# A two-layer decoder trunk: chunk 1 converted in halves, value copies ahead of the scan, and the first two expert chunks swapped in their places

### What is the reference?

```python
for i in range(DEPTH):                                     # DEPTH = 2
    h = x @ w_in[i]
    q_g, k_g, v_g, r_g, a_g, q_d, k_d, v_d, gate_in = jnp.split(h, SPLIT_POINTS, axis=-1)
    log_a = jax.nn.log_sigmoid(a_g @ w_alpha_up[i] + b_alpha[i]) / GLA_TAU
    o = gla_chunked(q_g, k_g, v_g, log_a)                  # reshaped to 4 heads
    o = o * lax.rsqrt(jnp.mean(jnp.square(o), axis=-1, keepdims=True) + RMS_EPS) * gla_norm[i]
    y_gla = (o * jax.nn.silu(r_g)) @ w_gla_o[i]
    y_att = dilated_branch(q_d, k_d, v_d, positions) @ w_att_o[i]
    g_gla, g_att = jnp.split(jax.nn.sigmoid(gate_in), N_BRANCH, axis=-1)
    mix = (g_gla * y_gla + g_att * y_att) @ w_out[i]
    x = layer_norm(DN_ALPHA * x + mix, ln1_g[i], ln1_b[i])
    y_moe = grouped_moe(x, w_router, b_router, w_e_gate[i], w_e_up[i], w_e_down[i])
    x = layer_norm(DN_ALPHA * x + y_moe, ln2_g[i], ln2_b[i])   # 16 experts of 1024 x 1024 x 3
```

### Which lines change?

The expert chunks 0 and 1 exchange places and fetch order: chunk 0 is fetched first into the ring's first place ("spare"), chunk 1 into "early" once the front's last products are done. Chunk 11, the first to be fetched behind a use, then follows chunk 0 in its place, no longer chunk 1. In the front, chunk 1 is loaded in two transfers of 1 MB and its high and low parts are made in two halves of four row blocks each; TensorE waits for both. ScalarE copies v00 and v01 out ahead of its wait for the scan, and makes chunk 5's high part before it copies v10 and v11.

```diff
--- before.py
+++ after.py
@@ -67,8 +67,8 @@
 
 RING = ["spare", "area0", "area1", "r0", "r1", "r2", "r3", "r4", "r5"]
 NORM_AT = 40
-FETCHED_FIRST = list(range(1, len(RING) + 1)) + [0, len(RING) + 1]
-PLACE = ["early"] + RING + ["late"]
+FETCHED_FIRST = [0] + list(range(2, len(RING) + 1)) + [1, len(RING) + 1]
+PLACE = RING[:1] + ["early"] + RING[1:] + ["late"]
 while len(PLACE) < PASS_CHUNKS:
     PLACE.append(RING[(len(PLACE) - 2) % len(RING)])
 PLACE[-1] = "r2"
@@ -192,8 +192,8 @@
 
 ACT_PLAN = Plan(
     [("xT00", 1), ("xT10", 1), ("x_hi", 1)]
-    + [("aT", 1), ("z0", 2), ("z1", 2), ("soft", 3), ("decay", 3)]
-    + [(f"v{c}{t}", 1) for c in range(2) for t in range(TT)] + [(f"r{j}", 1) for j in range(4)]
+    + [("aT", 1), ("z0", 2), ("z1", 2), ("soft", 3), ("v00", 1), ("v01", 1), ("decay", 3), ("v10", 1), ("v11", 1)]
+     + [(f"r{j}", 1) for j in range(4)]
     + [("ksn0", 1), ("ksn1", 1)] + [(f"sq{b}", 2) for b in range(4)] + [("rms", 1), ("on0", 4), ("alpha_x", 1)]
     + [(f"raw{i}", 5) for i in range(4)] + [("o_hi", 1)] + [(f"raw{i}", 5) for i in range(4, 12)] + [(f"vd{g}{t}", 1) for g in range(GROUPS) for t in range(TT)]
     + [s for i in range(17) for s in
@@ -235,7 +235,7 @@
 PRODUCTS = ((0, 0), (0, 1), (1, 0))
 
 
-HIGH_HALVES, LOW_HALVES = (18, 19, 20), (17, 18, 19, 20)
+HIGH_HALVES, LOW_HALVES = (1, 18, 19, 20), (1, 17, 18, 19, 20)
 
 
 def first_halves(which, layer, c):
@@ -386,6 +386,7 @@
         const_landed, positions_landed = sem("const_landed"), sem("positions_landed")
         router_landed = sem("router_landed")
         first_rows = sem("first_rows_of_chunk0")
+        chunk1_rows = sem("first_rows_of_chunk1")
         small_landed = sem("small_landed")
         ln1_landed = sem("ln1_landed")
         ln2_landed = sem("ln2_landed")
@@ -535,6 +536,9 @@
                     if c == 0:
                         sp.dma_start(staged(c)[:, 0:4, :], src[:, 0:4, :]).then_inc(first_rows, 16)
                         sp.dma_start(staged(c)[:, 4:8, :], src[:, 4:8, :]).then_inc(landed[0], 16)
+                    elif c == 1:
+                        sp.dma_start(staged(c)[:, 0:4, :], src[:, 0:4, :]).then_inc(chunk1_rows, 16)
+                        sp.dma_start(staged(c)[:, 4:8, :], src[:, 4:8, :]).then_inc(landed[1], 16)
                     else:
                         sp.dma_start(staged(c, width), src).then_inc(landed[c % STAGES], 16)
                     if layer == 0:
@@ -1071,7 +1075,11 @@
 
                 def high_half(c, half):
 
-                    act.wait_ge(landed[c % STAGES], front_loads + (c // STAGES + 1) * 16)
+                    if c == 1 and half == 0:
+                        act.wait_ge(weights_used, place_left(passes, f"r{STAGES + c}"))
+                        act.wait_ge(chunk1_rows, (layer + 1) * 16)
+                    else:
+                        act.wait_ge(landed[c % STAGES], front_loads + (c // STAGES + 1) * 16)
                     act.wait_ge(chunk_done, before + (c + 1))
                     ks = slice(4 * half, 4 * half + 4)
                     act.activation(parts(c)[:, 0, ks, :], staged(c)[:, ks, :], ACT.Copy, scale=W_SCALE)\
@@ -1086,7 +1094,8 @@
                 act.wait_ge(act_done, A("xT10"))
                 act.wait_ge(dve_done, D("xT11"))
                 act.activation(xT[:, :, 0, :], x_f32, ACT.Copy, scale=X_SCALE).then_inc(act_done, 1)
-                high(1)
+                high_half(1, 0)
+                high_half(1, 1)
                 high(2)
                 act.wait_ge(*Pn("a"))
                 act.activation(aT, bank[0:RANK, 2, 0:TOK], ACT.Copy, scale=UNSCALE).then_inc(act_done, 1)
@@ -1105,18 +1114,24 @@
                     act.wait_ge(const_landed, 16)
                 act.activation(lb, lb, ACT.Ln, bias=ones[:, 0:1]).then_inc(act_done, 1)
 
+                def values_out(c, t):
+
+                    name = f"v{c}{t}"
+                    act.wait_ge(*Pn(name))
+                    act.activation(v_g[:, t, c * 512:(c + 1) * 512], bank[:, BANK[name], :], ACT.Copy,
+                                   scale=UNSCALE).then_inc(act_done, 1)
+
+                values_out(0, 0)
+                values_out(0, 1)
                 act.wait_ge(dve_done, D("scan"))
                 act.activation(q_t, lb, ACT.Exp, scale=1.0 / TAU).then_inc(act_done, 1)
                 act.activation(k_t, lb, ACT.Exp, scale=-1.0 / TAU).then_inc(act_done, 1)
                 act.activation(zb, zb, ACT.Exp, scale=1.0 / TAU).then_inc(act_done, 1)
                 high(4)
-                for c in range(2):
-                    for t in range(TT):
-                        name = f"v{c}{t}"
-                        act.wait_ge(*Pn(name))
-                        act.activation(v_g[:, t, c * 512:(c + 1) * 512], bank[:, BANK[name], :], ACT.Copy,
-                                       scale=UNSCALE).then_inc(act_done, 1)
-                    high(5 + c)
+                high(5)
+                values_out(1, 0)
+                values_out(1, 1)
+                high(6)
                 for j in range(4):
                     act.wait_ge(*Pn(f"r{j}"))
                     act.activation(oT[:, 2 * j:2 * j + 2, :], halves(BANK[f"r{j}"]), ACT.Silu, scale=UNSCALE)\
@@ -1329,7 +1344,8 @@
                     V.tensor_copy(x_f32[:, 4:8, t * P:(t + 1) * P], quads(4 + t)).then_inc(dve_done, 1)
                 dve.wait_ge(act_done, A("x_hi"))
                 low_part((xT[:, :, 0, :], xT[:, :, 1, :]), x_f32, X_SCALE)
-                low(dve, before, 1)
+                low_half(dve, layer, 1, 0)
+                low_half(dve, layer, 1, 1)
                 low(dve, before, 2)
                 dve.wait_ge(small_landed, (layer + 1) * SMALL)
                 V.tensor_scalar(w_a16[:, 0, :, :], w_a[:, :, :], W_SCALE, None, ALU.mult).then_inc(dve_done, 1)
```

### What does the profiler show before the change?

The page is one execution under the profiler, slowest core; times in us unless marked ns, Lnnn a source line. Parts: engine busy times, 40 slices in busy tenths (PEclk is TensorE's granted clock), DMA queues, the critical chain, the costliest instruction groups (busy, mean ns, idle before and its releaser), DMA issues.

```text
span 1595.5 us, 21225 instructions
## 1 busy us (share of the span) xinstructions
PE 1470.8 (92%) x9214; PEld 812.9 (51%) x9214; DVE 543.6 (34%) x718; ACT 465.1 (29%) x577; POOL 2.3 (0%) x7
## 2 busy tenths in 40 slices
PE   7899999999999989889698999999999999898895
PEld 6478678754333323333275785886444343333331
DVE  3639756640111011011236487567401111011002
ACT  2758755430000000000037587563300000000000
POOL 0000000000000000000000000000000000000000
PEclk9999999999999999999989999999999999999998
DMA  9444644969999999999945266448799999999994
GB/s 331 145 160 161 213 164 157 368 246 420 428 428 426 427 428 428 427 428 427 384 158 178 88 211 211 159 171 331 279 428 428 427 426 427 430 426 427 427 429 189
DMA packets 88221, 512.35 MB, mean 321 GB/s; under 512 B 13200, under 2 KB 13456, under 8 KB 63296
## 3 DMA queue, kind: packets, MB, share of 16 engines
q1 hardware_dynamic: 87552, 508.88, 78.9%
q10 hardware_dynamic: 576, 2.10, 0.4%
HBM read 509.92 MB, written 1.05 MB: 320 GB/s over the span
## 4 chain that ended last, share of the span: by engine, by line
PE 69%; DMA 20%; DVE 4%; ACT 4%; issue 2%; SPq 0%; DVEq 0%; ACTq 0%
PE bank L990 29%; PE bank L656 19%; DMA ring<-in_w_e_gate 10%; PE bank L672 7%; DMA area<-in_w_e_gate 5%; DMA ring<-in_w_e_down 4%; PE bank L977 3%; PE bank L625 3%; PE bank L951 2%; ACT ring L1070 2%; PE bank L851 1%; PE bank L716 1%; DMA ring<-in_w_in 1%; PE bank L881 1%; ACT area L1154 1%
## 5 line engine op out<-in xcount | busy, mean ns | idle before, releaser
L990 PE MATMUL bank<-ring,area 128*64 128x512 f32 x1952 | 434.3, 597 | 37.8 <-DMA ring<-in_w_e_down 17.9
L990 PEld LDWEIGHTS bank<-ring,area 128*64 128x64 f32 x1952 | 137.6, 137 | 311.8 <-issue 257.3
L656 PE MATMUL bank<-xT,ring 128*128 128x256 f16 x2496 | 280.8, 274 | 6.0 <-ACT area L1154 2.5
L656 PEld LDWEIGHTS bank<-xT,ring 128*128 128x128 f16 x2496 | 242.4, 98 | 40.4 <-issue 7.0
L454 DVE SCALAR_TENSOR_TENSOR ring<-ring 128x4096 f16<-128x4096 f32 x38 | 167.9, 4424 | 90.7 <-ACT ring L1070 90.6
L1699 DVE TENSOR_TENSOR area<-bank,area 128x512 f32<-128x512 f32 x32 | 22.1, 692 | 463.4 <-PE bank L990 463.4
L990 PE MATMUL bank<-area 128*64 128x512 f32 x736 | 164.7, 595 | 14.8 <-DMA area<-in_w_e_down 5.0
L1070 ACT ACTIVATE ring<-ring 128x4096 f16<-128x4096 f32 x40 | 144.4, 3613 | 21.1 <-PE bank L656 12.1
L1685 DVE TENSOR_TENSOR x_nat<-x_nat,bank 128x512 f32<-128x512 f32 x64 | 41.4, 683 | 263.1 <-PE bank L977 263.1
L672 PE MATMUL bank<-ring,xT 128*128 128x512 f16 x480 | 109.8, 392 | 11.7 <-ACT area L1117 11.4
L990 PEld LDWEIGHTS bank<-area 128*64 128x64 f32 x736 | 52.0, 137 | 118.0 <-issue 96.0
(11 more groups left out here) (188 smaller groups left out, 1037.2 us busy)
## 6 DMA issues: line engine op xcount, KB each, us to landing
ring<-in_w_e_down SPq DMA_DIRECT2D x42, 2048.0 KB, 32.5
ring<-in_w_e_gate SPq DMA_DIRECT2D x40, 2048.0 KB, 33.3
ring<-in_w_e_up SPq DMA_DIRECT2D x40, 2048.0 KB, 32.2
ring<-in_w_in SPq DMA_DIRECT2D x36, 2048.0 KB, 7.8
area<-in_w_e_gate SPq DMA_DIRECT2D x18, 2048.0 KB, 31.1
area<-in_w_e_up SPq DMA_DIRECT2D x14, 2048.0 KB, 24.9
area<-in_w_e_down SPq DMA_DIRECT2D x14, 2048.0 KB, 36.6
spare<-in_w_e_up SPq DMA_DIRECT2D x10, 2048.0 KB, 38.0
```

Of the source, the lines that this page charges most:

```text
L656: mm = pe.matmul(bank[:, b, half * TOK:(half + 1) * TOK], w[:, wi, k, col:col + P], rhs[:, k, xi, :], start=(k == 0 and n == 0), stop=(k = ...
L990: mm = pe.matmul(bank[n * SLOTS:(n + 1) * SLOTS, b, :], lhs(k), weights(c, kk)[:, n * 512:(n + 1) * 512], start=(k == 0), stop=(k == KT - 1))
```

### How long did it take before?

| | before |
|---|---|
| median of 3 runs | 1596.8 us (1595.85 to 1597.87) |
| profiled execution | 1597.26 us, span 1595.5 us |
| PE busy | 1470.8 us (92%) |
| DVE busy | 543.6 us (34%) |
| ACT busy | 465.1 us (29%) |
| chain that ended last | PE 69%, DMA 20%, DVE 4%, ACT 4%, issue 2% |
| DMA | 512.35 MB, mean 321 GB/s |

### What happened to the run time?

The edit saved 0.55% of the run time.

The changed kernel takes 1589.25 us (median of 5 runs, 1584.89 to 1589.74) against 1596.8 us (1595.85 to 1597.87): the ratio is 0.9945, interval 0.9931 to 0.9959. That is 7.55 us less by the medians, 8.8 us less by the ratio. Measured again on another chip (in the last experiment) it took 1587.12 us against 1598.1 us, ratio 0.9931.

A forecast was written before the change was run, and what follows sets the result against it. At layer starts TensorE's chain through ScalarE and VectorE bounds the kernel, in the expert stage the weight stream. Gains of 3.8 + 4.1 + 1.6 = 9.5 us off 1596.8 us gave 1587.3 us, range 1583.5 to 1591.5 us.

The forecast's parts named there:

- second and third term: Front, both layers: value products' bank wait goes, 4.1 us net; expert stages: first ring refill leaves sooner, 1.6 us.
- the first term: Layer 0's start: halves end TensorE's 2.23 us idle for chunk 1 and its slow matmuls, gaining 3.8 us.
- The price in clock: Ahead of the r products: some 3.8 us of new idle lowers the clock, taking back 2 us per layer.
- The step that failed: Layer 0, chunk 1: converting in halves saves 2.2 us of idle plus 1.6 us of matmul time, 3.8 us.
- The first link: Layer 0: halves overlap ScalarE's 3.6 us with VectorE's 4.43 us, bringing chunk 1 about 4 us forward.
- The forecast's picture: Layer 0's start: TensorE no longer waits for chunk 1, whose 96 matmuls take 10.64 instead of 12.25 us.

The follow-up runs named there:

- the last experiment: The whole change with chunk 1 whole again, and the whole change again, on one chip: 1588.13 us and 1587.12 us against 1598.1 us for the kernel before.

### Why the time came out as forecast, and which term of the sum did not

The forecast was 1587.3 us, 9.5 us less than before, from three terms: 3.8 us for converting chunk 1 in halves, 4.1 us net for ScalarE's new order, 1.6 us for the exchange of the expert chunks. The measured median is 1589.25 us, 7.55 us less (8.8 us by the ratio 0.9945). The mechanisms of the second and third term are what the runs show. But the total is close partly by luck: the first term came to nothing, and the other two measured more than forecast (5.75 and 2.6 us, with intervals that hold the forecast too).

**The main cause is ScalarE's order.** TensorE's fourth value product waited 5.11 us in layer 0 and 6.31 us in layer 1 for a PSUM bank whose contents ScalarE copied out only behind the scan, the exponentials and a weight conversion. With the first two value products (v00 and v01) copied out ahead of the scan the wait is gone (all four products in one piece of 20.88 us), and TensorE waits for chunk 4's low part, which VectorE makes, instead. From the start of the product z of the decay inputs to the start of the next products, r, it now takes 26.91 instead of 30.99 us in layer 0 (66.46 - 39.55 against 72.68 - 41.69) and 28.11 instead of 31.67 us in layer 1. That is 4.1 and 3.6 us, close to the forecast 4.3 and 3.8 us. With this reordering alone on the kernel before, the ratio was 0.9964 (0.9950 to 0.9977), 5.75 us; the forecast, 4.1 us net, lies inside that interval.

**The price in clock was real, but not fixed.** The forecast took back 2 us per layer because an idle of some 4 us ahead of the r products would be followed by the half clock. In the profile of the changed kernel that cost 2.6 and 2.0 us (23.73 and 23.09 us for 192 matmuls that take 21.12 us at a granted clock of 1.00; the first 4 us of them in layer 0 came at 0.50). With dummy matmuls filling this idle time they took 21.12 us in both layers: without the idle the price is not paid. The kernel as a whole was not seen to be faster for it (ratio to before 0.9953 against 0.9945). Over the eight such stretches of the four profiles with the new order and no filling the r products took from 21.13 to 23.74 us, 22.8 us in the mean, so the price is 1.7 us on average. The Trainium skill, page "TensorE: Matmul & The Clock Gate", section "HAM oscillation — how this bites in real kernels", says that a long enough wait between bursts lowers the clock and that the next burst starts slow. The traces agree where the price is paid, behind waits of 3.91 and 5.11 us; r products of 21.13 and 21.14 us behind waits of 3.42 and 2.56 us show that it is not paid every time.

**The exchange of the expert chunks was undersized.** The reasoning was right: only the first refill of the ring leaves 3.5 us earlier, the second still waits for chunk 2, so the gain is not a chunk's 3.5 us but what the first transfer used to stick out over the second's issue. That was taken as 0.8 us per layer, from a transfer of 4.9 us counted from its issue. The expert stage is 1.48 us shorter (430.70 us in the mean of ten stages against 432.18 us in six, no overlap); with this part alone the ratio was 0.9984 (0.9975 to 0.9993), 2.6 us. The size was missed because the first refill landed only 7.8 us behind its issue. When the second was issued, 1.05 of its 2.10 MB were still to come, 2.5 us at 427 GB/s, of which 1.0 us comes back because the weight stream is fuller in the 10 us afterwards (3.97 against 3.56 MB).

**The step that failed is the one on the halves.** It said: TensorE stands idle 2.23 us for chunk 1 and its 96 matmuls then take 12.25 instead of 10.64 us, so converting the chunk in halves gains 3.8 us. With the halves alone on the kernel before the ratio was 1.0000 (0.9991 to 1.0009), so they gain at most 1.4 us. The first link held: chunk 1's low part was done at 21.48 to 22.47 us in the four profiles with the halves against 26.02 us before, about 4 us forward. What failed is that this is worth 3.8 us to TensorE every time. The idle and the 12.25 us were read as properties of the program, and they are only one form that the first 40 us take. In layer 0 of the seven profiles of changed kernels and the one of before, the same 64 q products, which stand ahead of chunk 1's, took 14.05 us four times and 15.46 to 16.04 us four times, with and without the halves. In the kernel with only the expert chunks exchanged, which converts chunk 1 whole, they took 16.02 us, the wait for the chunk was 0.26 us, and the 96 matmuls ran in 10.64 us. So with slow q products little of the idle is there to be gained. The forecast's picture came true in one profile, that of the kernel with the dummy matmuls: q products of 14.05 us, no wait, 10.64 us, and the next product 4.3 us earlier than before (34.02 against 38.35 us); but there a slow stretch lay in the value products, 22.36 us instead of 20.88 us. A gain at the layer's start is also given back later: with all three parts the r products started at 66.75 us and took 23.64 us, with the halves left out they started at 68.78 us and took 21.14 us, and the first expert matmul came at 345.90 and 345.70 us.

One thing stays open: why nothing of the halves reaches the end in the median. In the single profile of the kernel with the halves alone the first expert matmul of layer 0 came 2.8 us earlier than before, but 1.9 us of that are scatter, as a kernel whose front was not changed had it 1.9 us earlier too. The remaining 0.95 us lies within the interval of at most 1.4 us. That profile lost 1.6 us again in layer 1 to a slow gather (5.47 against 3.84 us); whether other executions lose it in the same way was not tried.

### What carries over to other kernels?

When an engine waits for a buffer, look at the order of the engine that empties it: a copy that depends on nothing but finished data was standing behind a wait for a scan, and moving it ahead was worth about 6 us of 1597 (3.7 to 8.0 us). Then size the gain by the next limit (here chunk 4's conversion), not by the wait that goes. And before an idle gap and the slow matmuls behind it are counted as a gain, see in a second profile of the same kernel whether they are there each time.

### What did the runs show of the hardware that was not expected?

Stretches at half rate move about between kernels whose instructions there are the same. TensorE's first 64 matmuls of a layer's weight products (q) are the same in all kernels, and in layer 0 they ran in 14.05 us or in 15.46 to 16.04 us. In the slow cases the first of them came at about half rate. Windows of this line alone in the changed kernel:

```profile
10.00:11.00 1.00, 1.00 (x3) 0.82 (x4) 1.00 1.05 391
11.00:12.00 1.00, 1.00 (x3) 0.76 (x3) 1.00 1.05 387
...
16.00:17.00 1.00, 1.00 (x6) 0.88 (x5) 1.00 1.06 387
```

Three matmuls started in 1 us, later six. The granted clock (the third number from the end) is given as 1.00 in all three windows, so at the start of these profiles the spacing of the matmuls is the better witness. In layer 1 both agree: in all eight profiles the q products took 15.50 to 16.88 us there, and in the kernel before four of them started in each microsecond at a granted clock of 0.50, later six or seven at 1.00. The Trainium skill, page "TensorE: Matmul & The Clock Gate", section "What's actually happening", says that the number of slow matmuls at a kernel's start differs from run to run. The eight profiles agree, with q products of 14.05 us in four and 15.46 to 16.04 us in four.

Slow stretches of some 3 to 4 us also came up behind idle times of only about half a microsecond, at the value products (granted clock 0.57 in the first 3.5 us of those of 22.36 us): 22.36 to 22.57 us instead of 20.88 us, in four of the ten cases that the five profiles with the new order hold (both layers of the filled kernel, one layer each of the kernels with the new order alone and without the halves), and in no layer of the two profiles of the whole change.
